# Splitting the first pooled weight tile block by block between key tiles

### What does this kernel compute?

```python
def multiscale_pool(u, w_pool, pool_scale):
    ...  # per group g of 128 channels: causal mean over windows 2, 4, 8, 16, less u itself
    y = jnp.einsum('blgc,gcd->blgd', p, w_pool).reshape(B, L, POOL_WIDTH)
    return y * pool_scale

z = rms_norm(h, attn_norm_g[l]) @ w_in[l]
u_pool, c_q, c_kv, k_rope = jnp.split(z, [s1, s2, s3], axis=-1)
y_pool = multiscale_pool(u_pool, w_pool[l], pool_scale[l])
y_mla = mla_group(c_q, c_kv, k_rope, ...)   # norms, keys, values, causal attention of 8 heads
h = h + jnp.concatenate([y_pool, y_mla], axis=-1) @ w_out[l]
g = rms_norm(h, ffn_norm_g[l])
h = h + (jax.nn.silu(g @ w_gate[l]) * (g @ w_up[l])) @ w_down[l]
```

### What was edited?

The first pooled tile's four blocks are split one at a time, on ScalarE and VectorE alike: block 0 where the whole tile was, block 1 behind the values of tile 2, block 2 behind those of tile 3. Block 3 follows on ScalarE behind the first half of the queries' high part, and on VectorE behind the low part of key tile 2. GpSimd's multiplication of the second pooled tile becomes four instructions of 512 columns, counted by the same semaphore.

```diff
@@ GpSimd, gain_weights
-                w = w_raw[s][:, :].rearrange("p (k c) -> p k c", k=KT // 2)
-                pool.tensor_tensor(w, w, cols[:, C_ATTN + KT // 2:C_ATTN + KT, None]
-                                   .to_broadcast([P, KT // 2, POOLW]), ALU.mult).then_inc(w_gained, 1)
+                for k in range(KT // 2):
+                    w = w_raw[s][:, POOLW * k:POOLW * (k + 1)]
+                    c = C_ATTN + KT // 2 + k
+                    pool.tensor_tensor(w, w, cols[:, c:c + 1].to_broadcast([P, POOLW]), ALU.mult)\
+                        .then_inc(w_gained, 1)
@@ ScalarE, split_hi
-                    a.wait_ge(w_gained, 1)
+                    a.wait_ge(w_gained, KT // 2)
...
+            def pool_high(k):
+
+                s = raw_slot(T_POOL)
+                if k == 0:
+                    a.wait_ge(raw_landed[s], raw_count(T_POOL))
+                    a.wait_ge(w_used, last_in(hi_slot, T_POOL) + 1)
+                    a.wait_ge(cols_landed, 16)
+                c = slice(POOLW * k, POOLW * (k + 1))
+                a.activation(w_hi[hi_slot(T_POOL)][:, c], w_raw[s][:, c], ACT.Copy,
+                             scale=cols[:, C_ATTN + k:C_ATTN + k + 1])\
+                    .then_inc(*((pool_hi_ready, 1) if k + 1 < KT // 2 else (w_hi_ready, 1)))
@@ ScalarE, order
-            split_hi(T_POOL)
+            pool_high(0)
             for t in (2, 3):
                 key_squares(t)
                 key_root(t)
                 kT_high(t - 2)
                 values(t)
+                pool_high(t - 1)
             qT_high(0)
+            pool_high(3)
             key_squares(4)
             split_hi(T_POOL + 1)
@@ VectorE
+            def pool_low(k):
+
+                s, w_h = raw_slot(T_POOL), w_hi[hi_slot(T_POOL)]
+                d.wait_ge(*((pool_hi_ready, k + 1) if k + 1 < KT // 2 else (w_hi_ready, T_POOL + 1)))
+                c = slice(POOLW * k, POOLW * (k + 1))
+                last = low_gained(w_lo[s][:, c], w_raw[s][:, c], w_h[:, c], C_ATTN + k)
+                if k + 1 == KT // 2:
+                    last.then_inc(w_lo_ready, 1)
@@ VectorE, order
-            split_lo(T_POOL)
+            pool_low(0)
             for t in (2, 3):
                 key_sums(t)
                 key_norm(t)
                 kT_low(t - 2)
                 values_low(t)
+                pool_low(t - 1)
             key_sums(4)
             qT_low(0)
             key_norm(4)
             kT_low(2)
+            pool_low(3)
             key_sums(5)
```

More of the change, by code:

```diff
@@ L732, in split_hi @@
                     last = a.activation(w_hi[hi_slot(n)][:, c], w_raw[s][:, c], ACT.Copy, scale=gain)
-                    if n == T_POOL and k + 1 < blocks:
-                        last.then_inc(pool_hi_ready, 1)
                 if half != 0:
                     last.then_inc(w_hi_ready, 1)
+            def pool_high(k):
[8 more added lines that the diff above has]
+                    .then_inc(*((pool_hi_ready, 1) if k + 1 < KT // 2 else (w_hi_ready, 1)))
             def split_x(b):
@@ L1031, in split_lo @@
                 s, w_h = raw_slot(n), w_hi[hi_slot(n)]
-                if n != T_POOL:
-                    d.wait_ge(w_hi_ready, n + 1)
+                d.wait_ge(w_hi_ready, n + 1)
                 if n in GAINS:
@@ L1037, in split_lo @@
                     for k in range(blocks):
[L1038 to L1041, removed]
                         c = slice(w * k, w * (k + 1))
```

### What did one profiled run look like?

The page is one execution under the profiler, slowest core; times in us unless marked ns, Lnnn a source line. Parts: engine busy times, 40 slices in busy tenths (PEclk is TensorE's granted clock), DMA queues, the critical chain, the costliest instruction groups (busy, mean ns, idle before and its releaser), DMA issues.

```text
span 259.5 us, 3721 instructions; the slowest of 8 cores (258.2 to 259.5 us)
## 1 busy us (share of the span) xinstructions
PE 239.4 (92%) x1405; PEld 208.3 (80%) x1405; DVE 193.0 (74%) x282; ACT 167.7 (65%) x220; POOL 67.0 (26%) x67
## 2 busy tenths in 40 slices
PE   7399999997587999999999988999999999999995
PEld 7399999875565978879999876778888888888983
DVE  1667995989748563777677347998996988969882
ACT  2658978665575423567868429796957929748550
POOL 1000060169527566003375266800000000000000
PEclk9989999999689999999999999999999999999999
DMA  6999999374000003649604749999999999999502
GB/s 126 304 310 320 323 318 321 143 205 167 0 0 0 4 1 112 213 152 264 234 1 135 218 162 279 301 348 337 319 350 332 330 345 342 327 340 327 234 0 81
DMA packets 10002, 55.95 MB, mean 216 GB/s; under 512 B 1360, under 2 KB 1616, under 8 KB 4608
## 3 DMA queue, kind: packets, MB, share of 16 engines
q1 hardware_dynamic: 9952, 55.67, 66.1%
q0 software_dynamic: 32, 0.03, 0.1%
HBM read 55.18 MB, written 0.52 MB: 215 GB/s over the span
## 4 chain that ended last, share of the span: by engine, by line
PE 72%; DVE 9%; DMA 6%; ACT 6%; POOLq 3%; issue 1%; SPq 1%; POOL 1%; ACTq 0%
PE ps L1390 19%; PE ps L1392 18%; PE ps L1391 18%; DMA x_raw<-in_x 6%; PE ps L1660 3%; POOLq L187 3%; PE ps L1675 3%; PE ps L1537 2%; PE ps L1674 2%; ACT w_hi L732 2%; DVE kT_lo L1207 2%; DVE w_lo L1027 2%; DVE ks L1191 1%; PE ps L1641 1%; PE ps L1638 1%
## 5 line engine op out<-in xcount | busy, mean ns | idle before, releaser
L1046 DVE TENSOR_TENSOR w_lo<-w_raw,w_hi 128x2048 fp32r<-128x2048 f32 x31 | 69.4, 2286 | 6.9 <-ACT w_hi L732 6.9
L732 ACT ACTIVATE w_hi<-w_raw 128x2048 fp32r<-128x2048 f32 (+2 forms) x43 | 72.2, 1724 | 0.9 <-DMA w_raw<-in_w 0.9
L670 POOL TENSOR_TENSOR w_lo<-w_raw,w_hi 128x2048 fp32r<-128x2048 f32 (+1 forms) x8 | 33.7, 4214 | 36.8 <-ACT w_hi L732 36.8
L1390 PE MATMUL ps<-w_hi,gT_hi 128*128 128x512 f32 (+1 forms) x96 | 36.7, 382 | 0.4 <-POOL w_lo L670 0.4
L1392 PE MATMUL ps<-w_hi,gT_lo 128*128 128x512 f32 (+1 forms) x96 | 35.9, 374 | 0.0
L1391 PE MATMUL ps<-w_lo,gT_hi 128*128 128x512 f32 (+1 forms) x96 | 35.8, 373 | 0.0
L1294 DVE TENSOR_TENSOR probT_lo<-ps,probT_hi 128x384 fp32r<-128x384 f32 x24 | 13.2, 555 | 11.6 <-ACT probT_hi L945 11.2
L1390 PEld LDWEIGHTS ps<-w_hi,gT_hi 128*128 128x128 f32 x96 | 18.0, 188 | 4.2 <-POOL w_lo L670 0.9
L1392 PEld LDWEIGHTS ps<-w_hi,gT_lo 128*128 128x128 f32 x96 | 18.0, 188 | 3.5
L1391 PEld LDWEIGHTS ps<-w_lo,gT_hi 128*128 128x128 f32 x96 | 18.1, 188 | 3.1
L1390 PE MATMUL ps<-w_kv_hi,x_hi 128*128 128x288 f32 (+1 forms) x64 | 19.1, 299 | 0.1
(11 more groups left out here) (219 smaller groups left out, 603.9 us busy)
## 6 DMA issues: line engine op xcount, KB each, us to landing
w_raw<-in_w SPq DMA_DIRECT2D x39, 1024.0 KB, 13.8
x_rows<-in_x_rows SPq DMA_DIRECT2D x7, 512.0 KB, 8.5
w_raw<-in_w SPq DMA_DIRECT2D x3, 768.0 KB, 17.8
x_raw<-in_x SPq DMA_DIRECT2D x2, 1024.0 KB, 14.4
w_kv_raw<-in_w_kv SPq DMA_DIRECT2D x2, 576.0 KB, 7.5
x_raw<-in_x SPq DMA_DIRECT2D x1, 1104.0 KB, 21.7
x_raw<-in_x SPq DMA_DIRECT2D x1, 576.0 KB, 7.6
x_raw<-in_x SPq DMA_DIRECT2D x1, 512.0 KB, 10.9
```

The source lines that it names most:

```text
L670: pool.tensor_tensor(w_lo[s][:, 0:w], w_raw[s][:, 0:w], w_hi[hi_slot(n)][:, 0:w].bitcast(F32), ALU.subtract).then_inc(w_lo_on_pool, 1)
L732: last = a.activation(w_hi[hi_slot(n)][:, c], w_raw[s][:, c], ACT.Copy, scale=gain)
L1046: last = d.tensor_tensor(w_lo[s][:, 0:w], w_raw[s][:, 0:w], w_h[:, 0:w].bitcast(F32), ALU.subtract)
L1390: pe.matmul(out, l_h, r_h, start=first, stop=False)
```

### What were the times without the change?

| what | value |
|---|---|
| time, median of 3 runs | 260.97 us (260.35 to 261.56) |
| profiled execution, span of the slowest core | 259.5 us |
| busy: TensorE / VectorE / ScalarE / GpSimd | 239.4 / 193.0 / 167.7 / 67.0 us |
| share of TensorE in the chain that ended last | 72% |
| granted TensorE clock, mean of the core | 0.980 |
| granted clock from 64.9 to 71.4 and from 71.4 to 77.9 us | 0.6 and 0.8 (tenths) |

### Faster or slower?

Change in run time: +1.3%.

| | before | after |
|---|---|---|
| time, median | 260.97 us | 264.61 us (from 263.46 us, 5 runs) |
| ratio to before | | 1.0126, 95% interval 1.0096 to 1.0155: slower by 1.3%, clear of the noise |
| span of the profiled execution | 259.5 us | 262.6 us |
| mean granted clock, die medians | 0.980, 0.980 | 0.970, 0.971 |
| granted clock from 84 to 92 us, slowest core | 1.00 | 0.50 |

One run after the change took 281.51 us with the granted clock of one die disturbed (0.84 to 0.93 on its cores); the ratios leave such runs out, and so do the times of the experiments (two of the ten runs of the second) and the differences between times, for which the changed kernel stands at 264.33 us, the median of its other four runs.

A forecast was written before the change was run, and what follows sets the result against it. VectorE was taken to set the pace where the change acts, ScalarE and TensorE waiting on it. Terms of -3.0, -2.4 and +2.7 gave -2.7 us, so 258.3 us, 8 times in 10 between 256.8 and 260.1.

The forecast's parts named there:

- TensorE's gap ahead of the turn of key tile 1: Three split pieces leave VectorE ahead of key tile 2: -3.0 us, TensorE's gap falling from 4.1 to about 1 us.
- the clock holds there: After that shorter gap TensorE keeps its clock: 0.84 on transposes, six times 0.20 on passes, about 0.4 on query turn, -2.4 us.
- Three of the four pieces of the split come back later on VectorE: Behind tiles 2 and 3 and the fourth tile's norm, on the chain: 2.7 of their 3.0 us charged.
- I count nothing for them: GpSimd's quarters of the second pooled tile's gain end long before ScalarE reads them: no time charged.
- From there the gain should last: From the pooled products TensorE runs almost without gaps to the end, its progress freeing the loads: the 2.7 us gain stays.
- The way to the other side: Gaps of 2 to 3 us near query turn and key tile 4 lower the clock: near 262.5 us; chance of slower 0.05.

The follow-up runs named there:

- the second: Changed kernel with GpSimd's low split of the second pooled tile as four instructions of 512 columns in place of one of 2048: 261.07 us, ratio 1.000.

### Why was the prediction wrong?

The main cause: the fourth piece of the split was put where GpSimd runs a single 4.57 us instruction on the second pooled tile. VectorE could not go on until it ended, so the piece took 2.92 us in place of 0.74. TensorE then stood idle for 3.60 us, its granted clock fell to 0.50 (1.2 GHz), and the pooled products behind it, where TensorE sets the time, lost 4.86 us. With that one piece moved to a place where GpSimd had no long instruction the kernel took 257.99 us; with GpSimd's instruction cut into four the piece took 1.31 us and the kernel 261.07 us; with the piece left there and the idle time filled with unused products, the kernel took 259.48 us; as changed, 264.61 us; before, 260.97 us.

- **TensorE's gap ahead of the turn of key tile 1 (the eight transposes of its keys) falls from 4.1 to about 1 us, and the clock holds there: right.** It fell to 0.95 us, and the transposes took 1.05 us in place of 1.91. By the turn of key tile 2, with one of the pieces already back on VectorE, the change was ahead by 5.46 us, where 5.4 was forecast (3.0 for the gap and 2.4 for the clock).
- **Three of the four pieces of the split come back later on VectorE, at about 1.0 us each, for 2.7 us in all: the term that was mis-sized.** It took the mean of the old row (4.06 us for four) as the price anywhere. Two of them took 0.74 us and the third 2.92, for 4.40 us together. The price depends on what GpSimd runs at that moment. The trace of before had GpSimd's 4.59 us split at 77.00 us, right behind ScalarE's 1.90 us one, and the change puts the fourth piece where that split runs. The prediction followed VectorE, ScalarE and TensorE through the new order and left GpSimd's split out; of GpSimd it named only the quarters of the gain ("I count nothing for them"). By itself this moved the sum little: at the turn of key tile 4, where the pooled products start, the change was still ahead by 2.27 us, and 2.7 was forecast.
- **"From there the gain should last": the step that failed, and through the held piece.** The held piece widened the gap ahead of the turn of key tile 4 to 3.60 us, the clock fell, and the 2.27 us ahead became 2.59 us behind by the turn of key tile 6, a swing of 4.86 us. What followed the gap was TensorE-bound, as the prediction said, and that is why a lower clock there hurt in full: 0.21 us from pass to pass of the pooled products in place of 0.11. With the piece still held and the idle time filled, the clock stayed at 1.00 and the kernel took 259.48 us.
- **The way to the other side was named, and too cheaply judged.** The forecast was that the clock might fall later, into the pooled products, for near 262.5 us, at a chance of 0.05 for slower. (By its own terms, 3.0 us less, 2.7 and 2 more on 260.97, it would be 262.7.) The mechanism was that one, and the time came out about 2 us above it: a loss of 4.86 us where 2 were allowed. The prediction feared it from gaps of 2 to 3 us; what made the gap 3.60 us was the held piece.
- **With no long hold the total came out near the forecast, in part by luck.** With the fourth piece moved the kernel gained 3.1 us (261.09 us of before in those runs, less 257.99), close to the 2.7 that was forecast. But 2.7 us was charged for three returning pieces. The first of them came back at no visible cost (the 5.46 us above), and on a core of that kernel whose clock held at the query transposes the other two cost 0.7 us between the turns of key tiles 2 and 4 (9.31 us against 8.61). On its slowest core the clock fell at the second half of the query transposes and that stretch took 10.80 us.

The Trainium skill (TensorE: Matmul & The Clock Gate, section "What's actually happening") puts it as "the default state is throttled, and activity releases the throttle". The kernel with filled idle time agrees: the unused products, its only difference from the changed kernel, held the granted clock at 1.00 from 80 to 92 us, where the changed kernel had 0.50 for most of it.

### What carries over to other kernels?

When a piece of VectorE work with both tensor inputs in SBUF is moved, lay GpSimd's timeline beside its new place: a short piece that meets a long GpSimd instruction costs what is left of that instruction (here 2.2 us on top of 0.74). Price such a piece in its new place, not by the mean of its old row. A gap on TensorE is cheap or dear by what comes behind it: ahead of a TensorE-bound stretch this one cost 4.9 us more, so check first where the largest remaining gap will stand.

### What was not expected of the hardware?

- The two engines wait for each other in both directions. In the changed kernel GpSimd's four instructions for the gain of the second tile took 1.03 to 1.04 us each but for one of 1.52 us, which ran while VectorE's second piece did; VectorE's piece kept its 0.74 us, as the GpSimd instruction ahead of it ended just as the piece began.
- Operations of VectorE that read PSUM were not held by GpSimd's 4.57 us split: the low part of key tile 2 (1.22 us at 73.70 us) took what it took everywhere else, and so did the normalisation ahead of it.
- A gap of the same length does not always have the same result. With GpSimd's split made of four instructions, TensorE was idle for 2.0 us ahead of the turn of key tile 4 on all eight cores, and from 76 to 92 us the granted clock was 1.00 on four of them and 0.79 to 0.89 on the others. Their spans were 254.7 to 256.1 and 257.1 to 257.7 us. What decides it on one core or another was not tested.
